# Gathers ahead of the shared second products, one branch behind the last scatters, and second weights issued from ScalarE

## The chip, the cores and the metric

The kernel runs on one core of one Trainium2 chip. The metric is the device time of one execution in microseconds (us); lower is better.

## What is computed

A decoder trunk of two layers over 256 tokens of width 1024, in float32. Each layer has a mixer (convolution, retention, sparse attention) and then a mixture of experts; the change touches the second part and the seam between the layers. Cut to that part:

```python
def moe(x, router_w, router_b, w1, w3, w2, ws1, ws3, ws2):
    s = jax.nn.sigmoid(xt @ router_w)
    ...
    _, eidx = lax.top_k(jnp.where(emask, sb, -jnp.inf), TOPK)
    ...
    h = jax.nn.silu(xb @ w1[e]) * (xb @ w3[e])
    y = (h * gb[..., None]) @ w2
    shared = (jax.nn.silu(xt @ ws1) * (xt @ ws3)) @ ws2
    return y + shared
for l in range(DEPTH):
    h = hybrid_mixer(x, ...)
    x = layer_norm(DN_ALPHA * x + h, ln1_g[l], ln1_b[l])
    h = moe(x, ...)
    x = layer_norm(DN_ALPHA * x + h, ln2_g[l], ln2_b[l])
```

There are 64 routed experts (8 per token) and one shared expert, each with 256 hidden columns.

## The kernel before

Every engine has its own program, and semaphores join them. The order of the work is written out by hand.

**First and second products.** An expert's first weights (w1 and w3 together, 2 MiB) are loaded by load_up, its second weights (w2, 1 MiB) by load_down. There are six slots; slot 4 of the second weights is the tile x, slot 5 is two half_slot tiles, which takes two DMAs. The shared expert is load 0, the routed ones are loads 1 to 64, in the order of ORDER: the first six are fixed, the later ones follow the rank of the experts by the number of tokens that chose them (order, a row of expert numbers that VectorE writes as the router's result). A ranked load therefore reads a register first (expert_of, L552) and then issues (L538 first weights, L544, L546 and L549 second weights).

**Steps.** STEPS lists 28 steps. A step works on 128 seats, given to one, two or three experts in groups of 32. Step p on TensorE (pair_step): wait for the copied gather (xg_ready), turn_picks(p + 1) (L1046), step_down(p - 1, 0) (L1102), step_up(p) (L1094, pair_up), scatter of half 0 (L1138), step_down(p - 1, 1) (pair_used), gather_chunks for step p + 2 (L1067), turn_pair_hidden (L1119), scatter of half 1. ScalarE in the same step: the gate values for step p + 2 (L1442), gated_output of half 0, the SiLU, after pair_used gated_output of half 1 (L1438), and, after the gather, copy_chunks (L1428).

**Slots and SP.** Load v goes where load v - 6 was. freed_by(p) gives the loads whose predecessor is used in step p. SP waits for pair_up of step p and issues the first weights of freed_by(p), then waits for pair_used of step p and issues the second weights of freed_by(p - 1), all in one queue. Over all steps with a gather, one frees one slot, seventeen free two (seven of them with slot 5) and seven free three (two of them with slot 5).

**The start of the expert phase.** After the router, TensorE forms the places, turns gates and places (L1021, L1024), and runs down(t, h), the second product of the shared expert for token block t and half h (L1012, slot 0 of the second weights), among the order product (L1030), the held product (L1033) and the seat products (L1037, seats_done). VectorE turns the seat products into seat_place (L1502) and make_picks (L1917). Then the gathers of the first two steps, turn_picks(0), and three residual products (L994, alpha times x into the output banks; the last sets x_used and frees the tile x for load 4). The pipeline of steps starts behind them. down(1, 1) counts as the first pair_used, for which SP waits before load_down(6, 0).

**The end.** last_step does the last step_down and reads the number of further rounds (rounds_wanted, L441). Two branches follow: with more rounds wanted, last_scatters and further_rounds (pair_round); with none, last_scatters alone (L1231, L1235). VectorE norms the result (L1793 to L1807), and TensorE turns it for the next layer (L648).

Of the kernel before, what the change touches and what calls it, by code (L numbers as in the profile page):

```python
# [18 lines left out]
T = 256  # L19
# [157 lines left out]
def build(nc, a, out):  # L177
    with ExitStack() as ctx:
# [92 lines left out]
        hidden, hiddenT = [nq_buf[:, i * TT * FE:(i + 1) * TT * FE].rearrange("p (t f) -> p t f", t=TT) for i in range(2)]  # L271
# [96 lines left out]
        ident_ready = lsem("ident_ready")  # L368
# [67 lines left out]
        def down_ready(eng, v):  # L436
            s = v % E_SLOTS
            eng.wait_ge(down_loaded[s], (16 if s <= ARENA_SLOTS else 32) * (v // E_SLOTS + 1))

# [32 lines left out]
        def _(sp):  # L472
# [12 lines left out]
            for l in range(L):  # L485
# [54 lines left out]
                def load_down(v, s, w2=None):  # L540
                    w = w2 if w2 is not None else moe_w2[l, v - 1]
                    if s < ARENA_SLOTS:
                        home = arena[:, ARENA_SLOTS * 2 * KD * FE + s * KD * FE:ARENA_SLOTS * 2 * KD * FE + (s + 1) * KD * FE]
                        sp.dma_start(home.rearrange("p (j n) -> p j n", j=2), w).then_inc(down_loaded[s], 16)  # L544
                    elif s == ARENA_SLOTS:
                        sp.dma_start(x[:, :, :], w).then_inc(down_loaded[s], 16)  # L546
                    else:
                        for j in range(2):
                            sp.dma_start(half_slots[j][:, :], w[:, j, :]).then_inc(down_loaded[s], 16)  # L549

                def expert_of(v):
                    return sp.value_load(order[:, v - 1:v], min_val=0, max_val=NE - 1)  # L552
# [3 lines left out]

                def next_down(v):
                    load_down(None, v % E_SLOTS, moe_w2[l, expert_of(v)])

                def freed_by(p):  # L560

                    return [v for v in range(E_SLOTS + 1, NE + 1) if STEP_OF[v - E_SLOTS] == p]
# [21 lines left out]
                sp.wait_ge(pair_used, 1)  # L584
                load_down(6, 0)
                sp.wait_ge(x_used, 1)
                load_down(4, 4)
                for p in range(PAIRS):
# [6 lines left out]
                    if p > 0 and freed_by(p - 1):  # L595
                        sp.wait_ge(pair_used, p + 1)
                        for v in freed_by(p - 1):
                            next_down(v)
# [45 lines left out]
        def _(pe):  # L644
# [55 lines left out]
            for l in range(L):  # L700
# [291 lines left out]
                def residual(t, h, first=False):  # L992
# [199 lines left out]
                for i in range(BATCH):  # L1192
                    if i >= 2:
                        pe.wait_ge(xg_dve if i % 2 else xg_ready, 1)
# [875 lines left out]
```

## Time and profile before

| what | value |
|---|---|
| median of 3 runs | 1777.58 us (1775.93 to 1779.86) |
| the profiled execution's own time | 1778.03 us |
| its span, first to last instruction | 1776.2 us |
| TensorE busy | 1677.7 us, 94% |
| VectorE busy | 608.4 us, 34% |
| ScalarE busy | 356.1 us, 20% |
| DMA | 523.28 MB, mean 295 GB/s |
| expert phase of layer 1, first step_up to last step_down | 416.55 to 877.27 us |

Busy time is the sum over an engine's instructions; matmuls overlap, so a busy TensorE is not one at its peak. Times within the profile count from the first instruction. "issue" in the chain of waits is time in which an engine waited for nothing that the profile shows. SPq, ACTq and PEldq are the sequencers of SP, ScalarE and TensorE.

### The profile page before, as it was taken

The page shows a single profiled execution, that of the slowest core. Times are in us where ns is not written, and L with a number is a line of the kernel's source. Part 1 is how long each engine was busy: PE and PEld are TensorE (multiplying, and loading weights), DVE is VectorE, ACT ScalarE, POOL GpSimd, SP SyncE. Part 2 cuts the span into 40 slices and gives each one's busy share as a digit, 9 for nine tenths or more (in the row PEclk, how much of TensorE's full clock was granted, in tenths as well). Part 3 has the DMA queues.
Part 4 walks back from the last instruction along what each step waited for, and adds up shares of the span by engine and source line. Part 5 has one row for each costly group of instructions (what it writes and reads, how often), then busy time and mean ns, then how long its engine had stood idle before and what let it go on. Part 6 is the DMA issues. An engine that isn't in the chain of part 4 may idle for free.

```text
span 1776.2 us, 25553 instructions
## 1 busy us (share of the span) xinstructions
PE 1677.7 (94%) x10180; PEld 926.5 (52%) x10181; DVE 608.4 (34%) x1532; ACT 356.1 (20%) x650; POOL 0.3 (0%) x5
## 2 busy tenths in 40 slices
PE   7999999999989999789789999999999899998997
PEld 6555778754434434344275557787544344443442
DVE  4943512153422222122269445121544222221223
ACT  1133421011111111111111244200211111111111
POOL 0000000000000000000000000000000000000000
PEclk9999999999999999999989999999999999998999
DMA  7432353666999999999744323536569999999995
GB/s 315 155 142 95 127 205 117 247 250 265 407 426 423 422 426 425 423 425 423 300 151 148 137 103 134 190 134 253 243 271 405 426 424 423 423 426 422 425 423 205
DMA packets 68610, 523.28 MB, mean 295 GB/s; under 512 B 7437, under 2 KB 16013, under 8 KB 33165
## 3 DMA queue, kind: packets, MB, share of 16 engines
q1 hardware_dynamic: 68492, 521.64, 72.6%
q8 instruction: 84, 1.38, 0.3%
q14 instruction: 34, 0.27, 0.0%
HBM read 520.56 MB, written 1.05 MB: 294 GB/s over the span
## 4 chain that ended last, share of the span: by engine, by line
PE 76%; DMA 15%; DVE 3%; SPq 2%; issue 2%; ACT 1%; DVEq 0%; ACTq 0%
PE ps L669 18%; PE ps L1094 18%; PE ps L677 16%; PE ps L1102 9%; DMA half_slot<-in_moe_w_dram 5%; DMA arena<-in_moe_w_dram 4%; PE ps L1067 4%; PE ps L1138 4%; DMA x<-in_moe_w_dram 4%; SPq L552 1%; DMA arena<-in_w_g_dram 1%; PE ps L1012 1%; PE ps L966 1%; PE ps L1046 1%; SPq L538 1%
## 5 line engine op out<-in xcount | busy, mean ns | idle before, releaser
L1094 PE MATMUL ps<-arena,wide 128*32 128x512 f32 (+1 forms) x2240 | 342.9, 596 | 0.0
L669 PE MATMUL ps<-wide,arena 128*128 128x256 f32 x1152 | 257.9, 385 | 14.7 <-DMA arena<-in_w_ab_dram 10.7
L669 PEld LDWEIGHTS ps<-wide,arena 128*128 128x128 f32 x1152 | 220.6, 193 | 46.2 <-DMA arena<-in_w_ab_dram 10.4
L1102 PE MATMUL ps<-arena,PT 128*32 128x512 f32 (+1 forms) x1120 | 196.1, 632 | 26.4 <-DMA x<-in_moe_w_dram 15.7
L1094 PEld LDWEIGHTS ps<-arena,wide 128*32 128x32 f32 (+1 forms) x2240 | 101.1, 112 | 180.1 <-issue 179.9
L1954 DVE SCALAR_TENSOR_TENSOR y_slots<-ps,slot_gate,y_slots 128x512 fp32r<-128x512 f32 x110 | 82.6, 751 | 293.9 <-ACT y_slots L1438 293.9
L1094 PE MATMUL ps<-norm,wide 128*32 128x512 f32 x608 | 155.7, 595 | 0.0
L677 PE MATMUL ps<-arena,wide 128*128 128x512 f32 (+1 forms) x384 | 155.6, 560 | 0.0
L1094 PE MATMUL ps<-wide 128*32 128x512 f32 x640 | 144.6, 609 | 0.0
L1438 ACT ACTIVATE y_slots<-ps,slot_gate 128x512 fp32r<-128x512 f32 x110 | 75.7, 688 | 335.2 <-PE ps L1102 335.2
L1138 PE MATMUL ps<-y_slots,pickT 128*128 128x512 f32 x440 | 131.8, 421 | 9.7 <-DVE y_slots L1954 4.9
L1944 DVE TENSOR_TENSOR PT<-ps,PT 128x256 f32<-128x256 f32 x56 | 23.8, 425 | 301.8 <-ACT PT L1433 301.8
L1067 PE MATMUL ps<-pick,x_hi 128*128 128x256 f32 x448 | 116.1, 297 | 0.0
L677 PEld LDWEIGHTS ps<-arena,wide 128*128 128x128 f32 x384 | 71.9, 190 | 73.8 <-issue 70.8
L1138 PEld LDWEIGHTS ps<-y_slots,pickT 128*128 128x128 f32 x440 | 74.8, 190 | 66.8 <-issue 50.2
L1067 PE MATMUL ps<-pick,x_lo 128*128 128x256 f32 x448 | 109.4, 283 | 0.0
L1067 PEld LDWEIGHTS ps<-pick,x_hi 128*128 128x128 f32 x448 | 85.2, 190 | 42.9 <-issue 42.9
L1565 DVE SCALAR_TENSOR_TENSOR E<-shared_buf,arena,E 128x256 f32<-128x256 f32 x240 | 99.9, 480 | 0.1
L1102 PE MATMUL ps<-x,PT 128*32 128x512 f32 x304 | 91.4, 653 | 8.4 <-DMA half_slot<-in_moe_w_dram 8.4
L1433 ACT ACTIVATE PT<-ps 128x256 f32<-128x256 f32 x56 | 21.5, 384 | 358.2 <-PE ps L1094 358.2
L1102 PE MATMUL ps<-half_slot,PT 128*32 128x512 f32 x320 | 81.6, 626 | 11.8 <-DMA arena<-in_moe_w_dram 11.8
L1102 PEld LDWEIGHTS ps<-arena,PT 128*32 128x32 f32 (+1 forms) x1120 | 41.9, 113 | 92.3 <-issue 90.5
(278 smaller groups left out, 1634.7 us busy)
## 6 DMA issues: line engine op xcount, KB each, us to landing
arena<-in_moe_w_dram SPq DMA_DIRECT2D x86, 2048.0 KB, 15.8
arena<-in_moe_w_dram SPq DMA_DIRECT2D x86, 1024.0 KB, 19.2
norm<-in_moe_w_dram SPq DMA_DIRECT2D x22, 2048.0 KB, 15.9
wide<-in_moe_w_dram SPq DMA_DIRECT2D x20, 2048.0 KB, 14.7
x<-in_moe_w_dram SPq DMA_DIRECT2D x22, 1024.0 KB, 18.1
half_slot<-in_moe_w_dram SPq DMA_DIRECT2D x40, 512.0 KB, 18.3
third<-in_w_g_dram SPq DMA_DIRECT2D x6, 2048.0 KB, 7.8
arena<-in_w_g_dram SPq DMA_DIRECT2D x6, 2048.0 KB, 7.8
```

What stands on the lines that cost most here:

```text
L538: sp.dma_start(up_homes[s], w13 if w13 is not None else moe_w13[l, v - 1]).then_inc(up_loaded[s], 16)
L669: last = pe.matmul(out[:, i * T:(i + 1) * T], w[:, k, c * P:(c + 1) * P], act[:, k, :], start=(k == 0), stop=(k == kc - 1))
L677: last = pe.matmul(out[:, 0:cols], act[:, k, t * P:(t + 1) * P], w[:, k, :], start=(k == 0), stop=(k == KD - 1))
L1067: last = pe.matmul(ps[:, bank + c // KS, c % KS * n:(c % KS + 1) * n], x_parts[part][:, t, 2 * KS * i + c, :], pick[:, buf, t, :, :].rearr ...
L1094: last = pe.matmul(ps[rows, 6, :], xg[:, p // BATCH % 2, k, s + rows.start:s + rows.stop], w13[:, k, :, :], start=(k == 0), stop=(k == KD ...
L1102: last = pe.matmul(ps[rows, bank, :], hT[:, p % 2, j, rows], w_down[v % E_SLOTS][j][:, h * BANK:(h + 1) * BANK], start=(j == 0), stop=(j = ...
L1138: last = pe.matmul(ps[:, 2 * t + h, :], pickT[:, m % 4, t * P:(t + 1) * P], slots[:, part, :], start=False, stop=True, skip_group_check=True)
L1433: act.activation(silu_pair, ps[:, 6, 0:FE], ACT.Silu).then_inc(pair_silu, 1)
L1438: act.activation(slots[:, 0, :], ps[:, bank, :], ACT.Copy, scale=slot_gate[:, g:g + 1]) \
L1565: dve.scalar_tensor_tensor(out=conv_acc[:, k, :], in0=u_pad[:, k, bass.ds(2 * i + (tap + 1), T)], scalar=chan[:, k, bass.ds(2 * i + (tap + ...
L1944: dve.tensor_tensor(h_pair, ps[:, 6, FE:2 * FE], silu_pair, ALU.mult).then_inc(h_ready, 1)
L1954: dve.scalar_tensor_tensor(out=slots[:, 1, :], in0=ps[:, bank, :], scalar=slot_gate[:, g:g + 1], in1=slots[:, 0, :].bitcast(F32), op0=ALU. ...
```

## The change

**Start of the phase.** residual(0, 1) comes behind the turned places. The order product and the seat products follow with no down among them; then held, residual(1, 0) and residual(1, 1) with x_used. After the gathers and turn_picks(0) comes down(0, 0), and step_up(0) behind it. In step 0 turn_picks(1) and down(0, 1) stand behind step_up, and down(1, 0) and down(1, 1) behind turn_pair_hidden. hiddenT moves to another tile, since the gathers now overwrite its old one. On VectorE, caps comes behind the first make_picks, with a semaphore caps_ready ahead of the second gather.

**SP and ScalarE.** load_down(6, 0) is issued in the loop, behind the first weights of freed_by(0). The second weights of all later loads are issued by ScalarE, behind gated_output of half 1.

**The end.** The last scatters stand once, ahead of a single branch on further rounds.

```diff
-        hidden, hiddenT = [nq_buf[:, i * TT * FE:(i + 1) * TT * FE].rearrange("p (t f) -> p t f", t=TT) for i in range(2)]
+        hidden = nq_buf[:, 0:TT * FE].rearrange("p (t f) -> p t f", t=TT)
+        hiddenT = wide[:, 3, KD * T // 2:KD * T // 2 + 2 * T].rearrange("p (j t) -> p j t", j=2)
...
-        ident_ready = lsem("ident_ready")
+        ident_ready, caps_ready = lsem("ident_ready"), lsem("caps_ready")
...
+        def freed_by(p):
+
+            return [v for v in range(E_SLOTS + 1, NE + 1) if STEP_OF[v - E_SLOTS] == p]
+
+        def ranked_expert(eng, v):
+            return eng.value_load(order[:, v - 1:v], min_val=0, max_val=NE - 1)
+
+        def start_down(eng, s, w):
+            if s < ARENA_SLOTS:
+                home = arena[:, ARENA_SLOTS * 2 * KD * FE + s * KD * FE:ARENA_SLOTS * 2 * KD * FE + (s + 1) * KD * FE]
+                eng.dma_start(home.rearrange("p (j n) -> p j n", j=2), w).then_inc(down_loaded[s], 16)
+            elif s == ARENA_SLOTS:
+                eng.dma_start(x[:, :, :], w).then_inc(down_loaded[s], 16)
+            else:
+                for j in range(2):
+                    eng.dma_start(half_slots[j][:, :], w[:, j, :]).then_inc(down_loaded[s], 16)
+
...
-                    w = w2 if w2 is not None else moe_w2[l, v - 1]
-                    if s < ARENA_SLOTS:
-                        home = arena[:, ARENA_SLOTS * 2 * KD * FE + s * KD * FE:ARENA_SLOTS * 2 * KD * FE + (s + 1) * KD * FE]
-                        sp.dma_start(home.rearrange("p (j n) -> p j n", j=2), w).then_inc(down_loaded[s], 16)
-                    elif s == ARENA_SLOTS:
-                        sp.dma_start(x[:, :, :], w).then_inc(down_loaded[s], 16)
-                    else:
-                        for j in range(2):
-                            sp.dma_start(half_slots[j][:, :], w[:, j, :]).then_inc(down_loaded[s], 16)
+                    start_down(sp, s, w2 if w2 is not None else moe_w2[l, v - 1])
...
-                    return sp.value_load(order[:, v - 1:v], min_val=0, max_val=NE - 1)
+                    return ranked_expert(sp, v)
...
-                def next_down(v):
-                    load_down(None, v % E_SLOTS, moe_w2[l, expert_of(v)])
-
-                def freed_by(p):
-
-                    return [v for v in range(E_SLOTS + 1, NE + 1) if STEP_OF[v - E_SLOTS] == p]
-
...
-                sp.wait_ge(pair_used, 1)
-                load_down(6, 0)
...
-                    if p > 0 and freed_by(p - 1):
-                        sp.wait_ge(pair_used, p + 1)
-                        for v in freed_by(p - 1):
-                            next_down(v)
+                    if p == 0:
+                        sp.wait_ge(pair_used, 1)
+                        load_down(6, 0)
...
-                def residual(t, h, first=False):
+                def residual(t, h):
...
-                                     start=first, stop=True, skip_group_check=True)
+                                     start=True, stop=True, skip_group_check=True)
...
-                residual(0, 0, True)
+                residual(0, 0)
...
-                                         w_down[0][j][:, h * BANK:(h + 1) * BANK], start=(j == 0 and (t, h) != (0, 0)),
+                                         w_down[0][j][:, h * BANK:(h + 1) * BANK], start=False,
...
+                residual(0, 1)
...
-                pe.wait_ge(down_loaded[0], 16)
-                down(0, 0)
...
-                pe.wait_ge(held_ready, 1)
-                pe.matmul(ps[0:1, 7, 7 * NE:8 * NE], held, ident[0:NE, 0:NE], start=True, stop=True).then_inc(held_turned, 1)
-                down(0, 1)
...
-                down(1, 0)
-                down(1, 1).then_inc(pair_used, 1)
+                pe.wait_ge(held_ready, 1)
+                pe.matmul(ps[0:1, 7, 7 * NE:8 * NE], held, ident[0:NE, 0:NE], start=True, stop=True).then_inc(held_turned, 1)
+                residual(1, 0)
+                pe.wait_ge(x_hi_ready, TT)
+                pe.wait_ge(x_lo_ready, TT)
+                residual(1, 1).then_inc(x_used, 1)
...
-                    return rounds_wanted(pe)
-
-                def last_scatters(p):
+                    wanted = rounds_wanted(pe)
...
+                    return wanted
...
-                    if has(1):
+
+                    def turn_next():
...
+
+                    if has(1) and has(-1):
+                        turn_next()
...
+                    if not has(-1):
+                        turn_next()
+                        down(0, 1)
...
+                    if not has(-1):
+                        down(1, 0)
+                        down(1, 1).then_inc(pair_used, 1)
...
-                pe.wait_ge(x_hi_ready, TT)
-                pe.wait_ge(x_lo_ready, TT)
-                for i in range(BATCH):
-                    if i >= 2:
-                        pe.wait_ge(xg_dve if i % 2 else xg_ready, 1)
-                    gather_chunks(i, 0, 4 + 2 * (i % 2))
+                gather_chunks(0, 0, 4)
+                pe.wait_ge(caps_ready, 1)
+                gather_chunks(1, 0, 6)
...
-                residual(0, 1)
-                residual(1, 0)
-                residual(1, 1).then_inc(x_used, 1)
+                pe.wait_ge(down_loaded[0], 16)
+                down(0, 0)
...
-                    last_scatters(PAIRS)
...
-                with pe.If(wanted < 1):
-                    last_scatters(PAIRS)
...
+                        for v in freed_by(p - 1):
+                            start_down(act, v % E_SLOTS, moe_w2[l, ranked_expert(act, v)])
...
+                act.wait_ge(order_ready, 1)
...
-                dve.wait_ge(held_turned, 1)
-                do(dve.tensor_scalar(caps[:, 0:NE], ps[0:1, 7, 7 * NE:8 * NE], float(SEAT), None, ALU.mult))
...
+                dve.wait_ge(held_turned, 1)
+                do(dve.tensor_scalar(caps[:, 0:NE], ps[0:1, 7, 7 * NE:8 * NE], float(SEAT), None, ALU.mult), caps_ready)
```

TensorE, from the turned places (L1024) to the first gather (L1067); L1012 is down, L1030 order, L1033 held, L1037 the seats. Before:

```order
L1024 MATMUL ps<-consts,place 64x128 x2
L1012 MATMUL ps<-arena,wide 128x512 x2
L1030 MATMUL ps<-wide,consts 1x64
L1033 MATMUL ps<-consts,wide 1x64
L1012 MATMUL ps<-arena,wide 128x512 x2
L1037 MATMUL ps<-wide 128x112 x4
L1012 MATMUL ps<-arena,wide 128x512 x4
L1067 MATMUL ps<-pick,x_hi 128x256
```

With the change, where L1029 is order, L1033 the seats, L1037 held and L994 a residual:

```order
L1024 MATMUL ps<-consts,place 64x128 x2
L994 MATMUL ps<-x,consts 128x512
L1029 MATMUL ps<-wide,consts 1x64
L1033 MATMUL ps<-wide 128x112 x4
L1037 MATMUL ps<-consts,wide 1x64
L994 MATMUL ps<-x,consts 128x512 x2
L1067 MATMUL ps<-pick,x_hi 128x256
```

Four downs have gone from ahead of the gathers, and three residuals have come.

ScalarE, one step in which loads 11 and 13 are due, with the change (L1435 is the SiLU, L1440 gated_output, L446 the register load, L456 and L451 the DMAs, L1430 copy_chunks):

```order
L1435 ACTIVATE PT<-ps 128x256
L1440 ACTIVATE y_slots<-ps,slot_gate 128x512
L446 TENSOR_LOAD lists
L446 ISA x2
L456 ISA
L456 DMA half_slot<-in_moe_w_dram 128x1024
L456 ISA
L456 DMA half_slot<-in_moe_w_dram 128x1024
L446 TENSOR_LOAD lists
L446 ISA x2
L451 ISA
L451 DMA arena<-in_moe_w_dram 128x2048
```

The copy (L1430) follows them; before, it followed the gated output at once.

## Rows read from the trace of the kernel before

**Rows 1.** The page's first line.

```profile
span 1776.2 us, 25553 instructions
```

**Rows 2.** Stretches of layer 1: length, busy time by engine, TensorE clock, DMA share, GB/s.

```profile
420.00:425.00 5.00, 5.00 (x48) 2.37 (x41) 0.42 (x1) 0.39 (x1) 0.00 (x0) 1.00 0.11 48
...
455.00:850.00 395.00, 371.72 (x2852) 164.30 (x2854) 96.17 (x265) 68.00 (x118) 0.00 (x0) 0.97 1.01 423
```

**Rows 3.** Chain of waits (start, us, what): step_up of two steps that follow each other.

```profile
561.58 6.87 PE ps L1094 x64
...
576.95 6.87 PE ps L1094 x64
```

**Rows 4.** Page, costliest groups: step_down by slot; after the bar, idle time before.

```profile
L1102 PE MATMUL ps<-arena,PT 128*32 128x512 f32 (+1 forms) x1120 | 196.1, 632 | 26.4 <-DMA x<-in_moe_w_dram 15.7
...
L1102 PE MATMUL ps<-x,PT 128*32 128x512 f32 x304 | 91.4, 653 | 8.4 <-DMA half_slot<-in_moe_w_dram 8.4
...
L1102 PE MATMUL ps<-half_slot,PT 128*32 128x512 f32 x320 | 81.6, 626 | 11.8 <-DMA arena<-in_moe_w_dram 11.8
```

**Rows 5.** Page, DMA issues: count, size, median us from issue to landing.

```profile
arena<-in_moe_w_dram SPq DMA_DIRECT2D x86, 2048.0 KB, 15.8
arena<-in_moe_w_dram SPq DMA_DIRECT2D x86, 1024.0 KB, 19.2
```

**Rows 6.** Chain of waits at the start of layer 1's expert phase.

```profile
400.83 1.98 PE ps L1012 x4
...
405.04 1.07 PE ps L1037 x8
...
409.74 3.83 PE ps L1067 x32
...
413.75 2.62 PE ps L994 x6
...
416.55 7.00 PE ps L1094 x64
423.56 2.13 PE ps L1067 x16
...
429.08 6.87 PE ps L1094 x64
```

**Rows 7.** Timeline, VectorE: the first pick.

```profile
406.65 0.69 DVE L1917 TENSOR_TENSOR pick<-consts,seat_place 128x512 fp32r<-128x512 f32 x1
```

**Rows 8.** Chain of waits at the end of layer 1: last step_down, second half normed.

```profile
873.70 3.57 PE ps L1102 x32
...
891.84 1.30 DVE x L1807
```

**Rows 9.** The same two places at the end of layer 2.

```profile
1759.50 3.62 PE ps L1102 x32
...
1771.90 1.28 DVE x L1807
```

**Rows 10.** Line L1231: ns of one (min/median/max), first and last start.

```profile
L1231 PEldq COMPARE_BRANCH  x2: 1958/4146/6334, 875.4 to 1761.0; - x2
```

**Rows 11.** Timeline, SP: second weights, one in halves and two in a row.

```profile
470.72 0.85 SPq L549 DMA_DIRECT2D half_slot<-in_moe_w_dram  x2
...
572.20 1.42 SPq L544 DMA_DIRECT2D arena<-in_moe_w_dram  x2
```

**Rows 12.** Timeline of a step: gated output, copy of the gather, turn_picks.

```profile
571.50 0.69 ACT L1438 ACTIVATE y_slots<-ps,slot_gate 128x512 fp32r<-128x512 f32 x1 [2.60 <-PE ps L1102]
...
573.57 1.03 ACT L1428 ACTIVATE wide<-ps 128x1024 f32<-128x1024 f32 x1 [1.38 <-PE ps L1067]
...
574.65 0.44 PE L1046 MATMUL ps<-side,pick 128*128 128x136 f32 x2
```

**Rows 13.** Line L441 on ScalarE's sequencer, the register load at the layer's end.

```profile
L441 ACTq TENSOR_LOAD <-lists x2: 290/378/467, 877.3 to 1763.1; - x2
```

**Rows 14.** Timeline, TensorE: the last wait for weights in layer 1, before a step_down.

```profile
796.37 1.07 PE L1102 MATMUL ps<-arena,PT 128*32 128x512 f32 x2 [4.38 <-DMA x<-in_moe_w_dram]
```

## The prediction

> **What bounds the kernel now.** I began with the page: the span is 1776.2 us [rows 1], and the profiled execution took 1778.03 us, 0.45 us above the median of 1777.58 us. The change lies in the expert phases, some 461 us per layer, so I read stretches of layer 1's phase. Before it fills up, the DMA is partly idle (0.11 of its time busy at 420 to 425 us), and from 455 to 850 us it is busy throughout at 423 GB/s; in that stretch TensorE is busy for 371.7 of 395 us [rows 2]. Both are nearly full. A step that waits for nothing takes 15.37 us from one step_up to the next [rows 3]; 28 steps are 430 us. The 64 ranked experts bring 64 times 3 MiB, 201 MB, which takes 475 us at 423 GB/s.
>
> Next, who waits. All waits of TensorE for weights are in front of a step_down, none in front of a step_up, and they come to 26.4 + 8.4 + 11.8 = 46.6 us in two layers, 23.3 us in each [rows 4]. That is the order of the SP queue: second weights are issued behind the next first weights and land 19.2 us after the issue, first weights 15.8 us [rows 5].
>
> **The start of the phase.** Now the first step_up begins at 416.55 us and the second at 429.08 us [rows 6]. With the change, after the transposes end near 400.6 us: one residual of 2.62/3 = 0.87 us (three take 2.62), the order product 0.2 us, and the seat products of 1.07 us end at 402.8 instead of 406.11 us [rows 6], because no down stands ahead of them. VectorE has the first pick 1.23 us after them (the pick ran from 406.65 for 0.69 us, and seats were done at 406.11) [rows 7], so near 404.0 us; TensorE does held and two residuals meanwhile, until 404.7 us. Gathers 3.83, turn_picks 0.4 and down(0, 0) at 1.9 us follow [rows 6]: step_up(0) starts near 410.8 us, 5.75 us earlier. caps no longer stands ahead of the pick on VectorE, and the new wait for it has 0.2 us of work and some 2 us of room.
>
> That lead is given back: step 0 now also holds turn_picks 0.4 and down(0, 1) 1.9 us before the gather of 2.13 us [rows 6], and the two downs of token block 1, 3.7 us, behind the hidden transposes. 410.8 + 7.0 + 2.3 + 2.1 + 0.2 + 3.7 = 426.1 us, then turn_picks and step_down, 2.3 us: step_up(1) at 428.4 us against 429.08 us. **The lasting gain is 0.7 us**, the waits that go (0.9 us for the copied gather among them). x_used, and with it a 1 MiB load, comes near 404.7 instead of 416.4 us; the first weights behind pair_up of step 0 come 5.75 us earlier; the second weights of load 6 come at 426 instead of 410 us. Load 6 is first used in step 3, and the DMA is idle around it [rows 2], so I cost all three at nothing beyond the 0.7 us: the next free slots open with step_up(1). For the whole start I take -0.7 us per layer; the ends are 0 and, if the DMA's lead survived, -5.75 us.
>
> **The branch.** In layer 1 TensorE ends its last step_down at 873.70 + 3.57 = 877.27 us, and the second half of x is normed at 891.84 + 1.30 = 893.14 us, 15.87 us later [rows 8]. In layer 2 the same goes from 1763.12 to 1773.18 us, 10.06 us [rows 9]. The difference is the compare-and-branch ahead of the scatters: 6.33 us in one layer and 1.96 us in the other, where it fits behind the matmuls [rows 10]. With the scatters in front, layer 1 has layer 2's course. The branch then starts about 1.6 us after the last step_down and may take its 6.33 us, until 7.9 us; the transposes of the first half take about 2 us, to 9.9 us, before the second half is there at 10.06 us. It is just covered. **Gain 15.87 - 10.06 = 5.8 us, once**, since layer 2 has nothing to gain. If the branch took longer than 8 us there, each us would return; ends are 0 and 5.8 us.
>
> **Second weights from ScalarE.** Per load, SP spends 1.09 us (two in a row: the second starts 1.42 - 0.33 us after the first), and 0.52 us more where a load is cut into two halves (0.85 against 0.33 us) [rows 11]. On ScalarE the issues stand between the gated output of half 1 and the copy of the gathered chunks. That room is 573.57 - 571.50 = 2.07 us, and turn_picks on TensorE starts at 574.65 us, as the 1.03 us copy ends [rows 12]: an overrun of ScalarE moves TensorE one for one. No row shows a DMA issued from ScalarE. The nearest is its own register load, which runs beside an ACTIVATE and takes 0.29 to 0.47 us [rows 13]; so I let the issues begin with the gated ACTIVATE, at SP's pace. The last steps have no copy, so 25 count. By the step table one frees 1 slot (no overrun), ten free 2 (2.18 - 2.07 = 0.11 us), seven free 2 with the halved slot (0.63), five free 3 (1.20), two free 3 with the halved one (1.72). Sum 1.1 + 4.4 + 6.0 + 3.4 = 14.9 us per layer.
>
> What of it is paid? Between two DMA waits an overrun only shortens the next wait, and there are 23.3 us of waits [rows 4]. Paid are those before the first one, in steps 1 to 3 (0.11 + 0.11 + 0.63), and those after the last one, which is at 796 us in layer 1 [rows 14] (0.11 + 1.72): 2.7 us. Ends: 0, and 14.9 us plus 0.69 us per step if the register loads waited for the ACTIVATE.
>
> On SP nothing is late: its waits for pair_used go, and pair_up follows anyway. Behind the issues on ScalarE stand the copy and the next gate and SiLU, which have more room. The second weights no longer queue behind 2 to 6 MiB of first weights. That could shorten the waits, but each byte that comes sooner makes a first weight later, and with the DMA full until 850 us [rows 2] the total is the same; I take 0. The rule of the Trainium skill (DMA: Bandwidth & Descriptors, section Issuing engines are not separate DMA queues) is that DMAs of several issuing engines share the same 16 DMA engines, and only the issuing time is saved. By it alone, with no overrun on ScalarE, the sum would be -5.8 - 1.4 = -7.2 us, 1770.4 us.
>
> **The sum.** Per layer -0.7 + 2.7 = +2.0 us, twice +4.0 us; the branch -5.8 us; together -1.8 us. Against the profiled 1778.03 us that is 1776.2 us, against the median 1775.8 us.
>
> **Rivals.** (A) *Second weights in time.* All waits were for second weights that had queued behind first ones; on a queue of their own they land within a few us, and the first weights have room to spare (no wait in front of a step_up). The last wait, 4.38 us at 796 us [rows 14], would go in both layers. For it: rows 4 and 5. Against: the full DMA. -1.8 - 8.8 = -10.6 us: 1767.0 us. Chance 0.22.
>
> (B) *ScalarE becomes the pace*, the one on the slower side. If the register loads and issues start only when the gated ACTIVATE is done, 24 steps overrun by 0.69 us more: 14.9 + 16.6 = 31.5 us per layer. The waits can take 23.3 us, so it decides from there, and 8.2 us stay. 2 x (8.2 - 0.7) - 5.8 = +9.2 us, 1786.8 us; a little less, as a matmul after a wait takes 1.07 instead of 0.63 us [rows 4, 14]. Against it: rows 13. Chance 0.18.
>
> (C) *First weights late.* The two queues share, and step_up waits where it never did. One second weight in front of the last awaited first weight costs 1 MiB at 423 GB/s, 2.5 us per layer: 1775.8 + 5.0 = 1780.8 us. For it: a DMA that is never idle. Against: no wait there now. Chance 0.15. The same page of the Trainium skill (section Queues, rings and completion order) says that each DMA engine takes turns between the queues that have work; no row before the change has two loaded queues.
>
> (D) *The branch still costs*: its target is fetched late, and the next layer's transposes wait for all that was to be gained: 1775.8 + 5.8 = 1781.6 us. Chance 0.05.
>
> **How the numbers follow.** The forecast, 1775.8 us, has 0.40, with its own range of 1771 to 1780 us. What a measurement of this kernel can tell from no change is 0.2%, 3.6 us: faster ends at 1774.0, slower starts at 1781.1 us. Faster: 0.14 of the forecast's spread and all of A, 0.36. Same: 0.24 of the forecast and 0.07 of C, 0.31. Slower: 0.02, the rest of C, B and D, 0.33. The range runs from 1766 us, just past A, to 1786 us, most of B.
>
> **What would show it.** Right: first step_up near 5.7 us earlier relative to the router, second only some 0.7 us; 15.9 us from the last step_down to the second normed half becoming 10; ScalarE's issues at about 1.1 us each, turn_picks waiting 0.1 to 1.7 us for the copy; a saturated DMA from 455 us on, and waits for weights smaller by about 12 us per layer. Wrong: waits in front of step_up (C), hardly any waits before step_down and an earlier end (A), waits at turn_picks of over 0.8 us in ordinary steps (B), TensorE idle at the layer's end for a branch (D).

## The result and the profile after

The changed kernel takes 1782.7 us (median of 20 runs, 1777.5 to 1792.9), the kernel before 1778.8 us beside it (20 runs, 1775.9 to 1782.4). The ratio is 1.0028, with a 95% interval of 1.0016 to 1.0039. The change is slower, by 3.9 us by the medians and by about 5 us by the ratio, where 1775.8 us was forecast. The runs of the change also lie further apart, 15 us instead of 6.5 us. Times here and below are of fast runs: one run of experiment 7 (1833.2 us, at a lower granted clock) and one of experiment 10 (9581 us) are left out. The profiled execution is one of the slowest, 1791.2 us, so I use its rows for how the work goes and the medians for how long it takes.

From the page of the change: the span, two DMA queues (packets, MB, share of the 16 engines), step_down by slot with the idle time before it, and the DMA issues with their median us to landing.

```profile
span 1789.3 us, 25553 instructions
...
q1 hardware_dynamic: 49196, 399.99, 55.8%
q10 hardware_dynamic: 19296, 121.64, 16.5%
...
L1102 PE MATMUL ps<-arena,PT 128*32 128x512 f32 (+1 forms) x1120 | 193.2, 626 | 11.9 <-DMA arena<-in_moe_w_dram 11.9
...
L1102 PE MATMUL ps<-half_slot,PT 128*32 128x512 f32 x320 | 84.0, 649 | 24.6 <-DMA arena<-in_moe_w_dram 24.6
...
L1102 PE MATMUL ps<-x,PT 128*32 128x512 f32 x304 | 86.6, 619 | 7.1 <-DMA half_slot<-in_moe_w_dram 7.1
...
arena<-in_moe_w_dram SPq DMA_DIRECT2D x86, 2048.0 KB, 16.3
arena<-in_moe_w_dram ACTq DMA_DIRECT2D x78, 1024.0 KB, 22.5
```

There is now a second queue, q10, with 121.64 MB of second weights. First weights land 16.3 us after their issue, second weights 22.5 us (in [rows 5] 15.8 and 19.2 us). The idle time before step_down is still 11.9 + 24.6 + 7.1 = 43.6 us, against 46.6 us in [rows 4]. The order on SP had been taken for the cause of these waits; that order is gone, and the waits are not. They were also forecast to shrink by about 12 us per layer, since the delays on ScalarE would come out of them; they shrank by 1.5 us per layer.

The start of layer 1's expert phase, in the chain of waits (start, us, what; L1094 is step_up, L1012 down, L1067 the gathers). It answers to [rows 6].

```profile
404.90 3.83 PE ps L1067 x32
...
408.90 1.77 PE ps L1012 x4
410.67 7.00 PE ps L1094 x64
...
421.94 3.44 PE ps L1012 x8
...
427.40 6.87 PE ps L1094 x64
```

The first step_up starts at 410.67 us instead of 416.55, the second at 427.40 instead of 429.08 us. Between them lie the two downs of token block 1 that [rows 6] had ahead. The lasting lead is 1.7 us per layer.

The end of layer 1, in the same view ([rows 8] before):

```profile
884.44 3.62 PE ps L1102 x32
...
897.20 1.29 DVE x L1812
```

From the end of the last step_down, 888.06 us, to the end of the last normed half, 898.49 us, it is 10.4 us instead of 15.9. The compare-and-branch took 6.02 us in this layer (3.75 us in the other), from 889.6 to 895.6 us, beside VectorE's work. So the branch is covered, as forecast.

ScalarE in step 1 (timeline: start, us, engine and line, what, and in brackets the idle time before and what ended it):

```profile
437.32 0.69 ACT L1440 ACTIVATE y_slots<-ps,slot_gate 128x512 fp32r<-128x512 f32 x1 [2.60 <-PE ps L1102]
438.21 1.45 ACTq L451 DMA_DIRECT2D arena<-in_moe_w_dram  x2
439.70 1.02 ACT L1430 ACTIVATE wide<-ps 128x1024 f32<-128x1024 f32 x1 [1.70 <-PE ps L1067]
```

Behind the gated output ScalarE now loads two registers and issues two DMAs, one each 1.0 to 1.1 us, and copies the gathered chunks only then; in [rows 12] that copy stood free. What this costs TensorE at turn_picks (L1046), and one of the long waits for weights (L1102), also from the timeline:

```profile
472.69 0.45 PE L1046 MATMUL ps<-side,pick 128*128 128x136 f32 x2 [1.10 <-ACT wide L1430]
...
821.34 1.07 PE L1102 MATMUL ps<-half_slot,PT 128*32 128x512 f32 x2 [6.38 <-DMA arena<-in_moe_w_dram]
```

The waits for the copy come to 13.1 us in layer 1 and 13.0 us in layer 2; per step they are 0.3, 0.5, 1.1 or 1.5 us. So TensorE waits in the two layers 26.1 us for ScalarE and 43.6 us for weights, 69.7 us together. Before, these were some 2 us and 46.6 us [rows 4]. That is 21.1 us more; less 1.7 us at each start and 5.4 us at the end of layer 1 it makes 12.3 us, and the spans differ by 1789.3 - 1776.2 = 13.1 us. The waits account for the time of this execution, to within 1 us.

The last view shows what was not expected. Two stretches of layer 1 in pieces of 5 us (length, busy time of PE, PEld, DVE, ACT and POOL with instruction counts, TensorE clock, DMA share, GB/s):

```profile
680.00:685.00 5.00, 5.00 (x48) 1.50 (x38) 0.00 (x0) 0.20 (x1) 0.00 (x0) 1.00 0.90 375
685.00:690.00 5.00, 5.00 (x39) 3.13 (x38) 1.18 (x2) 0.87 (x2) 0.00 (x0) 1.00 0.84 300
840.00:845.00 5.00, 5.00 (x34) 1.80 (x38) 1.88 (x7) 0.69 (x2) 0.00 (x0) 1.00 0.99 362
845.00:850.00 5.00, 5.00 (x44) 1.80 (x37) 0.34 (x1) 0.38 (x1) 0.00 (x0) 1.00 0.70 289
850.00:855.00 5.00, 5.00 (x28) 3.55 (x26) 1.26 (x3) 1.71 (x2) 0.00 (x0) 1.00 0.84 293
```

Here the DMA runs dry in the middle of the phase, that is, it moves less than it could: 375 and 300 GB/s, then 362, 289 and 293. TensorE does not wait in these pieces, and SP issues nothing from 665.2 to 685.5 us: what was issued has nearly all landed, and the next loads wait for a slot that TensorE has still in use. In [rows 2] the DMA held 423 GB/s from 455 to 850 us. From 410 to 850 us the change moves 176.7 MB (the sum of stretches times their rates: 45 us at 280, 145 at 419, then 50 each at 424, 405, 414, 424 and 400), the kernel before 179.9 MB. As I read it, TensorE waits for a second weight that comes late (3.08 us at 673 us, 6.38 us at 821 us) and so frees its slots late, and the DMA then has nothing left to bring. That is a reading of the order of events, and the sizes do not follow it closely: in layer 2 the longest wait, 10.56 us at 1622 us, is followed by a small dip only, 393 and 398 GB/s from 1630 to 1650 us.

### The profile page after: what moved, and what is told of

The parts are those of the page before. It is cut to its first block, busy times and chain, and to the rows that moved or that the text cites. A ratio compares the mean times of both kernels' runs of the same rounds, so it can differ in the third digit from the quotient of the medians.

```text
span 1789.3 us, 25553 instructions
## 1 busy us (share of the span) xinstructions
PE 1674.2 (94%) x10180; PEld 922.3 (52%) x10181; DVE 607.9 (34%) x1532; ACT 356.1 (20%) x650; POOL 0.3 (0%) x5
## 3 DMA queue, kind: packets, MB, share of 16 engines
q10 hardware_dynamic: 19296, 121.64, 16.5%
## 4 chain that ended last, share of the span: by engine, by line
PE 73%; DMA 16%; DVE 3%; ACTq 3%; ACT 3%; issue 1%; DVEq 0%; SPq 0%
PE ps L669 18%; PE ps L1094 17%; PE ps L677 15%; PE ps L1102 10%; DMA arena<-in_moe_w_dram 10%; DMA half_slot<-in_moe_w_dram 5%; PE ps L1138 3%; PE ps L1067 2%; ACTq L446 1%; ACT wide L1430 1%; DMA arena<-in_w_g_dram 1%; ACTq L451 1%; PE ps L1012 1%; PE ps L966 1%; PE ps L1046 1%
## 5 line engine op out<-in xcount | busy, mean ns | idle before, releaser
L1094 PE MATMUL ps<-arena,wide 128*32 128x512 f32 (+1 forms) x2240 | 342.1, 598 | 0.0
L669 PE MATMUL ps<-wide,arena 128*128 128x256 f32 x1152 | 259.1, 386 | 14.2 <-DMA arena<-in_w_ab_dram 10.6
L1102 PE MATMUL ps<-arena,PT 128*32 128x512 f32 (+1 forms) x1120 | 193.2, 626 | 11.9 <-DMA arena<-in_moe_w_dram 11.9
L1094 PEld LDWEIGHTS ps<-arena,wide 128*32 128x32 f32 (+1 forms) x2240 | 100.2, 113 | 186.8 <-issue 186.8
L1094 PE MATMUL ps<-norm,wide 128*32 128x512 f32 x608 | 156.2, 595 | 0.0
L1440 ACT ACTIVATE y_slots<-ps,slot_gate 128x512 fp32r<-128x512 f32 x110 | 75.7, 688 | 334.7 <-PE ps L1102 334.7
L1094 PE MATMUL ps<-wide 128*32 128x512 f32 x640 | 140.8, 592 | 0.0
L1067 PE MATMUL ps<-pick,x_hi 128*128 128x256 f32 x448 | 116.6, 298 | 0.0
L1067 PE MATMUL ps<-pick,x_lo 128*128 128x256 f32 x448 | 109.3, 282 | 0.0
L1102 PE MATMUL ps<-half_slot,PT 128*32 128x512 f32 x320 | 84.0, 649 | 24.6 <-DMA arena<-in_moe_w_dram 24.6
L1067 PEld LDWEIGHTS ps<-pick,x_hi 128*128 128x128 f32 x448 | 85.0, 190 | 41.7 <-issue 41.2
L1102 PE MATMUL ps<-x,PT 128*32 128x512 f32 x304 | 86.6, 619 | 7.1 <-DMA half_slot<-in_moe_w_dram 7.1
L1435 ACT ACTIVATE PT<-ps 128x256 f32<-128x256 f32 x56 | 21.5, 384 | 354.8 <-PE ps L1094 354.8
L1067 PEld LDWEIGHTS ps<-pick,x_lo 128*128 128x128 f32 x448 | 85.3, 190 | 1.4 <-issue 1.4
## 6 DMA issues: line engine op xcount, KB each, us to landing
arena<-in_moe_w_dram SPq DMA_DIRECT2D x86, 2048.0 KB, 16.3
arena<-in_moe_w_dram ACTq DMA_DIRECT2D x78, 1024.0 KB, 22.5
```

The lines of the kernel that those rows point to most:

```text
L669: last = pe.matmul(out[:, i * T:(i + 1) * T], w[:, k, c * P:(c + 1) * P], act[:, k, :], start=(k == 0), stop=(k == kc - 1))
L1067: last = pe.matmul(ps[:, bank + c // KS, c % KS * n:(c % KS + 1) * n], x_parts[part][:, t, 2 * KS * i + c, :], pick[:, buf, t, :, :].rearr ...
L1094: last = pe.matmul(ps[rows, 6, :], xg[:, p // BATCH % 2, k, s + rows.start:s + rows.stop], w13[:, k, :, :], start=(k == 0), stop=(k == KD ...
L1102: last = pe.matmul(ps[rows, bank, :], hT[:, p % 2, j, rows], w_down[v % E_SLOTS][j][:, h * BANK:(h + 1) * BANK], start=(j == 0), stop=(j = ...
L1435: act.activation(silu_pair, ps[:, 6, 0:FE], ACT.Silu).then_inc(pair_silu, 1)
L1440: act.activation(slots[:, 0, :], ps[:, bank, :], ACT.Copy, scale=slot_gate[:, g:g + 1]) \
```

## The experiments

All times are medians of 4 to 12 runs, with the kernel before on the same chip beside them (1777.9, 1778.1 and 1777.8 us for experiments 1 to 4, 5 to 8 and 9 to 12). The number behind a time is its ratio to the kernel before, with the 95% interval in brackets. "Waits for weights" are those of TensorE in both layers, from the timeline of the one profiled execution. Two causes stood against each other: the copy on ScalarE that the issues hold up (theory O, for overruns), and the second queue itself, on which the second weights get the smaller share of the DMA (theory S, for shares).

**1. Second weights back on SP's queue**, the rest of the change kept.

```diff
+                    if p > 0 and freed_by(p - 1):
+                        sp.wait_ge(pair_used, p + 1)
+                        for v in freed_by(p - 1):
+                            start_down(sp, v % E_SLOTS, moe_w2[l, ranked_expert(sp, v)])
...
-                        for v in freed_by(p - 1):
-                            start_down(act, v % E_SLOTS, moe_w2[l, ranked_expert(act, v)])
```

> The changed kernel with the second weights of ranked loads issued by SP again, as before (start of the phase and branch as changed). Against the kernel before, the changed profile shows the second step_up 1.7 us earlier per layer and 5.4 us less at the layer's end. Theory O (ScalarE's overruns, some 14 us per layer, delay the release of slots and leave the DMA idle) and theory S (on two queues the second weights get a third of the DMA, since rows of 16 KB and of 8 KB take turns) both put all the loss on the queue: 1778.8 - 3.4 - 5.4 = 1770.0 us, ratio 0.995. If the loss were in the start of the phase, it would stay at 1780 us or more.

Measured: 1770.7 us (1768.0 to 1772.1), 0.9960 [0.9947, 0.9973]. Start and branch together are worth 7.3 us, and the second weights on ScalarE cost 12.0 us, the difference to the change. Its waits for weights are 52.3 us, more than in any kernel so far, and there are none for the copy. From its page:

```profile
L1106 PE MATMUL ps<-arena,PT 128*32 128x512 f32 (+1 forms) x1120 | 193.8, 624 | 30.4 <-DMA x<-in_moe_w_dram 18.6
...
arena<-in_moe_w_dram SPq DMA_DIRECT2D x86, 1024.0 KB, 20.0
```

and two of the stretches in which the change ran dry:

```profile
680.00:685.00 5.00, 5.00 (x40) 3.39 (x36) 1.63 (x5) 1.81 (x3) 0.00 (x0) 1.00 1.02 428
685.00:690.00 5.00, 5.00 (x52) 1.43 (x44) 2.02 (x6) 0.69 (x1) 0.00 (x0) 1.00 1.01 429
840.00:845.00 5.00, 5.00 (x42) 2.23 (x45) 2.04 (x7) 1.71 (x2) 0.00 (x0) 1.00 1.02 431
845.00:850.00 5.00, 5.00 (x52) 1.43 (x44) 0.19 (x1) 0.00 (x0) 0.00 (x0) 1.00 1.00 421
```

The DMA stays full. From 410 to 850 us this kernel moves 180.2 MB, 3.5 MB more than the change; at 424 GB/s that is 8.2 us of transfer.

**2. Issues on ScalarE behind the copy**, so that copy and turn_picks are early again and the second queue stays.

```diff
-                        for v in freed_by(p - 1):
-                            start_down(act, ...)
...
                         copy_chunks(m % BATCH, (m // BATCH + 1) % 2)
+                    if has(-1):
+                        for v in freed_by(p - 1):
+                            start_down(act, ...)
```

> The changed kernel with ScalarE's issues behind copy_chunks, so that nothing stands ahead of the copy; the second weights start some 3 us later, on the same queue. Theory O: overruns gone from turn_picks, so close to the kernel with the SP queue, 1770 to 1773 us. Theory S: the shares are as they were and the loads start later, waits before step_down remain or grow: 1780 us or more.

Measured: 1783.4 us (1776.6 to 1786.1), 1.0034 [1.0021, 1.0047], no better than the change. The waits for the copy are gone (0), and those for weights have grown to 58.3 us, in an execution of 1776.6 us, the fastest of the five. The copy is not needed for the loss: without any overrun it is still there. The edit has a price of its own that was not measured apart, as the issues now start some 2 us later (439.34 us, 2.97 us behind the start of the gated output, where the change has 0.89 us).

**3. ScalarE's overruns without the second queue**: experiment 1, with the register loads on ScalarE (two for each weight) and no DMA.

```diff
+                        for v in freed_by(p - 1):
+                            for _ in range(2):
+                                ranked_expert(act, v)
```

> The kernel with the SP queue again, and on ScalarE, where the issues stood, two register loads per load and no DMA: some 1 us per load ahead of the copy, as with the issues. Theory O: the time of the changed kernel, 1782 us, 12 us above the kernel with the SP queue. Theory S: as the kernel with the SP queue, within 3 us of it.

Measured: 1773.3 us (1770.1 to 1777.5), 0.9974 [0.9962, 0.9987]. TensorE waits 16.8 us for the copy and 32.1 us for weights, together 48.9 us, where experiment 1 has 52.3 us. So 16.8 us of overruns cost 2.6 us; the rest is taken out of the waits for weights, as the prediction said of the overruns. The two sets of runs overlap, so the 2.6 us are a rough figure, and the change has more overruns, 26.1 us.

**8. The same with three register loads** for each weight, beyond what the waits can take.

> The kernel with the SP queue and three register loads per load ahead of ScalarE's copy in place of two (overruns of about 26 us in all, as in the changed kernel, in place of 16.8). If overruns are absorbed by waits for weights until those run out, 1774 to 1778 us, with waits for weights of some 25 us in two layers; if they are paid in full, 1783 us.

Measured: 1798.4 us (1797.0 to 1801.1), 1.0113 [1.0098, 1.0129]. Two of its steps, from the timeline:

```profile
733.30 0.44 PE L1050 MATMUL ps<-side,pick 128*128 128x136 f32 x2 [2.97 <-ACT wide L1434]
...
753.10 0.44 PE L1050 MATMUL ps<-side,pick 128*128 128x136 f32 x2 [2.70 <-ACT wide L1434]
```

The waits for the copy are 77.3 us, those for weights 0.2 us, and against experiment 1 it is 27.7 us slower; 77.3 - 52.3 = 25.0 us is what could not be taken out of the waits. From there each us of ScalarE counts nearly in full. The overruns were expected at 26 us, as in the change, and came to three times that; 26 us of them without the second queue were not measured.

**9. The queue alone**: the kernel before, with the second weights issued on ScalarE where the change has them.

```diff
-                    if p > 0 and freed_by(p - 1):
-                        sp.wait_ge(pair_used, p + 1)
-                        for v in freed_by(p - 1):
-                            next_down(v)
...
+                        for v in [v for v in range(E_SLOTS + 1, NE + 1) if STEP_OF[v - E_SLOTS] == p - 1]:
+                            start_down(act, ...)
```

> The kernel before with the queue change alone: second weights of ranked loads issued by ScalarE, start of the phase and branches as before. If the parts add up: 1778.0 + (1782.7 - 1770.7) = 1790 us. If the queue costs only together with the changed start, 1778 to 1783 us.

Measured: 1794.2 us (1789.9 to 1801.0), 1.0082 [1.0068, 1.0095]: 16.4 us slower than before, 14.6 us by the ratio (12.1 to 16.9 us). Experiment 1 prices the queue at 12.0 us; with five runs in each, whether the two differ stays open. It also shows the dry stretch: 376 GB/s from 800 to 850 us, against 423 before.

**10. The branch alone**: the kernel before, with one branch behind the scatters.

```diff
-                with pe.If(wanted > 0):
-                    last_scatters(PAIRS)
...
-                with pe.If(wanted < 1):
-                    last_scatters(PAIRS)
```

(with the two scatters and their waits written once, ahead of the branch).

> The kernel before with the last scatters ahead of one branch, nothing else. The trace of the changed kernel puts the gain at 5.4 us, once: 1772.6 us. Then the start of the phase has the other 2 us of the 7.3 us between the kernel before and the kernel with the SP queue.

Measured: 1773.8 us (1769.2 to 1777.2), 0.9981 [0.9972, 0.9990]. By the ratio that is 3.4 us (1.8 to 5.0 us). In its trace the last step_down of layer 1 ends at 875.9 us and the second half is normed at 886.4 us, 10.4 us later, 5.4 us less than in [rows 8].

**Why does the second queue cost?** The next runs ask how the DMA engines share. In the change, from 485 to 505 us, where both queues have work:

```profile
DMA packets 801, 8.54 MB, mean 427 GB/s; under 512 B 96, under 2 KB 96, under 8 KB 99
...
q1 hardware_dynamic: 386, 5.54, 64.9%
q10 hardware_dynamic: 414, 2.99, 35.7%
```

The queues move almost the same number of packets, 386 and 414, but a packet of the first weights is a row of 16 KB and one of the second weights 8 KB: 5.54 against 2.99 MB. With the halved slot, whose rows have 4 KB, it was 113 packets and 1.62 MB against 115 packets and 0.46 MB (480 to 485 us). So the second weights, which TensorE awaits, get a third of the rate or a fifth, while the first weights, for which it never waits, run ahead.

**4. First weights in two DMAs with rows of 8 KB**, the rest as in the change.

```diff
-                    sp.dma_start(up_homes[s], ...).then_inc(up_loaded[s], 16)
+                    for j in range(2):
+                        part = slice(j * KD * FE, (j + 1) * KD * FE)
+                        sp.dma_start(up_homes[s][:, part], src[:, part]).then_inc(up_loaded[s], 16)
```

> The changed kernel with each load of first weights in two DMAs, whose rows are 8 KB, as those of the second weights. Theory S: with equal rows the two queues get half each, second weights land in some 12 to 16 us in place of 22.5, waits before step_down shrink, 1774 to 1778 us, unless waits before step_up take their place. Theory O: no difference, 1782 us.

Measured: 1780.5 us (1777.9 to 1785.5), 1.0016 [1.0007, 1.0025], 2.2 us less than the change. The shares are now even (490 to 495 us):

```profile
DMA packets 289, 2.11 MB, mean 423 GB/s; under 512 B 32, under 2 KB 32, under 8 KB 32
...
q1 hardware_dynamic: 144, 1.05, 50.4%
q10 hardware_dynamic: 144, 1.05, 50.4%
```

Second weights land after 14.2 us instead of 22.5, first ones after 20.5 to 22.7 instead of 16.3, and the waits for weights fall to 36.2 us. They have also changed places. In this kernel L1097 is step_up and L1105 step_down:

```profile
L1097 PE MATMUL ps<-arena,wide 128*32 128x512 f32 (+1 forms) x2240 | 351.0, 611 | 23.6 <-DMA arena<-in_moe_w_dram 17.8
...
L1105 PE MATMUL ps<-arena,PT 128*32 128x512 f32 (+1 forms) x1120 | 183.6, 598 | 0.0
...
L1097 PE MATMUL ps<-wide 128*32 128x512 f32 x640 | 146.1, 610 | 12.7 <-DMA arena<-in_moe_w_dram 12.7
```

All of the 36.2 us now stand in front of step_up, and none in front of step_down: with even shares the first weights are the late ones. The DMA does not run dry at 680 to 690 or 840 to 850 us (418 to 423 GB/s). But with rows of 8 KB a full stretch moves only 418 to 420 GB/s instead of 423 to 425.

**11. The same rows on the one queue**, experiment 1 with rows of 8 KB, to price that rate.

> The kernel with the SP queue, first weights in two DMAs of 8 KB rows. With one queue the shares play no part. The runs with 8 KB rows showed 418 to 420 GB/s in the full stretches in place of 423 to 425, 1%, which is 4.7 us per layer: 1780 us. If the row size costs nothing, 1770.7 us. It says how the two runs with even rows on two queues are to be read.

Measured: 1775.5 us (1774.6 to 1778.5), 0.9987 [0.9978, 0.9996]: 4.8 us over experiment 1. That is half of what was expected, 9 us. Less that price, experiment 4 would be near 1775.7 us; if the two costs add up, evening out the shares takes back some 7 of the 12 us.

**5. Even rows with the issues behind the copy**, experiments 2 and 4 together.

> The kernel with ScalarE's issues behind the copy, and first weights in two DMAs with rows of 8 KB: equal shares and no overrun. Theory S: the losses of both parts are gone, 1770 to 1774 us, as the kernel with the SP queue (1770.7). If two queues cost time whatever their shares (first weights then wait in turn, or the DMA is slower), it stays at 1778 us or more.

Measured: 1790.2 us (1787.6 to 1791.8), 1.0060 [1.0048, 1.0072], a clear miss. Here even shares do not help: less 4.8 us for the rate it is 1785.4 us, against 1783.4 us for experiment 2. Its chain of waits at the end of layer 1:

```profile
838.12 29.42 DMA norm<-in_moe_w_dram
...
867.68 8.76 PE ps L1097 x64
```

The first weight of the very last step (slot norm) is what TensorE now waits for, 9.8 us, and behind that stands a whole step, not only a step_down. The step_up behind the wait takes 8.76 us instead of 6.87 us: the granted clock, 1.00 ahead of the wait, was 0.50 (1.2 GHz) from 865 to 870 us and 0.89 from 870 to 875 us. As in experiment 4, all waits for weights, 66.8 us, are in front of step_up, and first weights land after 22.1 to 24.8 us.

**6. Second weights ahead of the first on the one queue**, experiment 1 turned round.

```diff
+                    if p > 0 and freed_by(p - 1):
+                        sp.wait_ge(pair_used, p + 1)
+                        for v in freed_by(p - 1):
+                            start_down(sp, ...)
                     for v in freed_by(p):
                         next_up(v)
```

> The kernel with the SP queue, where from step 1 on SP waits for pair_used and issues the second weights of the step before ahead of the first weights of this step. Theory S says that what counts is when second weights land against when they are needed: they would land in some 5 to 10 us in place of 20, waits before step_down nearly go, and first weights come 5 us later, for which no wait was seen: 1765 to 1769 us. If the DMA's total is what counts, 1770 us, with the waits moved to step_up.

Measured: 1779.0 us (1776.8 to 1784.1), 1.0004 [0.9995, 1.0013], 8.4 us over experiment 1, with no second queue. Second weights land after 15.4 instead of 20.0 us, first ones after 20.5 to 22.5 us, and all waits for weights, 54.1 us, are in front of step_up here too. The end of layer 1 is that of experiment 5:

```profile
841.04 21.49 DMA norm<-in_moe_w_dram
...
862.66 8.77 PE ps L1102 x64
```

**12. One first weight ahead**, then the second weights, then the other first ones.

> The kernel with the SP queue, but in each step SP issues one load of first weights, then the second weights after pair_used, then the other first weights. The order theory (second weights are the ones awaited, and every first weight that lands ahead of them lengthens the wait): second weights land in some 12 to 15 us in place of 20, waits before step_down fall, 1766 to 1770 us. If the order is of no account while the DMA is full, 1770.7 us; if first weights then come late at the end of the phase, above 1773 us.

Measured: 1770.3 us (1769.1 to 1771.6), 0.9958 [0.9945, 0.9970], the same as experiment 1. Some of its waits have moved in front of step_up, where there were none:

```profile
L1100 PE MATMUL ps<-wide 128*32 128x512 f32 x640 | 149.1, 620 | 20.9 <-DMA arena<-in_moe_w_dram 20.9
```

Its waits for weights come to 48.5 us, against 52.3 us. The second weights land after 18.9 us, where 12 to 15 us had been expected.

**7. Smaller rows for the awaited weights**: experiment 2 with the second weights in two DMAs with rows of 4 KB.

```diff
-                eng.dma_start(home.rearrange("p (j n) -> p j n", j=2), w).then_inc(down_loaded[s], 16)
+                for j in range(2):
+                    eng.dma_start(home[:, j * D:(j + 1) * D], w[:, j, :]).then_inc(down_loaded[s], 16)
```

> The kernel with ScalarE's issues behind the copy, and all second weights in two DMAs with rows of 4 KB against 16 KB of the first weights: a fifth of the DMA for the second weights where both queues have work. Theory S: landing of second weights rises from 18 to 25 us or more, time from 1783.4 to over 1795 us. Against theory S: within 3 us of 1783.4 us.

Measured: 1801.2 us (1791.7 to 1806.1), 1.0119 [1.0091, 1.0147], 18 us over experiment 2. The direction is that of the shares; how much of the 18 us is a lower rate of 4 KB rows was not measured apart, and its trace is not read here.

The fastest versions are experiments 1 and 12, 7.3 and 7.5 us below the kernel before.

## Why the prediction was wrong, step by step

**The start**, forecast at -0.7 us per layer, is right in its course and a little larger: the first step_up came at 410.67 us (forecast 410.8), the second at 427.40 us (forecast 428.4), 1.7 us per layer. The times agree: experiment 1 gains 7.3 us, experiment 10 gains 3.4 us of it, which leaves 3.9 us for two layers.

**The branch**, forecast at -5.8 us, is right in its mechanism; the trace shows 5.4 us and the timed runs 3.4 us. The branch is covered, with 6.02 us of it beside 10 us of VectorE's work. Why the timed gain is the smaller one stays open. Rival D is out.

**ScalarE's overruns**, forecast at 14.9 us per layer, measured 13.1 us; an issue with its register load took 1.0 to 1.1 us. The first register load started at 437.3 us, with the gated ACTIVATE (437.32 us), and the first DMA at 438.21 us. So rival B, which had the loads start behind the ACTIVATE, is out. That waits for weights absorb most of them is shown by experiments 3 and 8: 16.8 us cost 2.6 us, and 77.3 us cost 27.7 us. The forecast for what is paid, 5.4 us in two layers, was not tested at the size that the change has. In the change itself the waits for weights did not shrink by the overruns: they stayed at 43.6 us.

**The step that failed** is the one on the order of landing: "each byte that comes sooner makes a first weight later, and with the DMA full until 850 us [rows 2] the total is the same; I take 0". It measured +12.0 us (experiment 1 to the change) and +16.4 us (before to experiment 9), and no overrun on ScalarE is needed for it (experiment 2). The premise was the error. I took for granted that the second weights, once on a queue of their own, come sooner. The engines served the two queues with nearly equal numbers of packets, so the second weights came later, 22.5 us after the issue instead of 19.2 or 20.0. The DMA was then not full until 850 us: it ran dry at 680 to 690 and at 840 to 855 us, as I read it because the slots came free late, behind TensorE's waits for second weights. The 3.5 MB that it lacks, 8.2 us in the profiled layer 1, are the larger part of the loss there; the profiled execution is one of the longest, so this is not a share of the median. Rival A had the same premise with the opposite result, and rival C had the first weights late, where it was the second. Where second weights did land sooner, with even shares (experiments 4 and 5) or by their order on one queue (experiment 6), rival C's waits in front of step_up appeared, and the time was not the same either: 8.4 us more in experiment 6. So the step fails in both directions.

With measured terms the sum is -3.9 for the start, -3.4 for the branch and +12.0 for the queue, +4.7 us, where the change has 1782.7 - 1778.8 = +3.9 us. That is no test of the terms, since the start and the queue are themselves differences to experiment 1. The independent one is experiment 9, 16.4 us for the queue: with it the sum would be +9.1 us.

The Trainium skill (DMA: Bandwidth & Descriptors, section Queues, rings and completion order) says that an engine takes turns between the queues that have work and switches at the end of a packet, which by that page holds several descriptors. The nearly equal counts in the profile, 386 to 414, agree with turns of equal length; how long a turn is they do not show. I had cited it for rival C and priced it at one weight of 2.5 us, without asking what a turn is worth in bytes: the sizes of the rows were in the code. By the other rule that I cited (the same page, section Issuing engines are not separate DMA queues), with only the issuing time saved, the sum was 1770.4 us. Experiment 1, without the queue, has 1770.7 us, which is near that sum by chance: -3.4 and -3.9 us stand where it had -5.8 and -1.4 us. The change has 12 us more: here the issuing engine changed the order of landing, and with it the time.

**What stays open.** That moving the queue costs the time is shown in both directions (experiments 1 and 9). That the share of the bytes is the reason is supported by experiment 4, and experiment 5, taken alone, speaks against it. Experiments 4, 5 and 6 have in common that the waits stand in front of step_up: the second weights come sooner there than they are needed. In experiments 5 and 6 a first weight of the last step lands last, with a wait of 9.8 or 4.8 us and a whole step behind it. That would explain why both are slower than their partners, but no run shows it by itself, and the waits before the last step were not traded one for one. How much of the 12 us is the share of the bytes and how much something else that two queues do is so not settled beyond experiment 4's 7 us. Nor is it known why the runs of the change lie further apart, 15 us in 20 runs against 6.5 us in 20 runs of the kernel before.

## What to carry to other kernels

Before you move some transfers of a full DMA onto a second queue, compare the row sizes: the queues shared by packets here, so the one with the smaller rows gets the smaller share, and it should not be the one that an engine awaits. Evening the rows out can move the waits to the other transfers, as it did here. On one queue the order of issue is a schedule; a second queue gives it up, and the loss shows as dry stretches later on, far from the wait that began them. An overrun on an engine beside such waits can cost little as long as it is shorter than they are (16.8 us cost 2.6 us here, beside 52.3 us of waits), which also means that taking it away may gain little.

## What the hardware showed beyond what was expected

- Two loaded queues were served with nearly equal numbers of packets: 386 to 414 with rows of 16 and 8 KB, 113 to 115 with rows of 16 and 4 KB, 144 to 144 with 8 and 8 KB.
- Rows of 16 KB moved 423 to 425 GB/s and rows of 8 KB 418 to 420 GB/s in full stretches, and this 1% cost 4.8 us in the whole kernel.
- The compare-and-branch of the two layers took 6.02 and 3.75 us with the change, 6.33 and 1.96 us before [rows 10].
